# A new order of the weights, paced loads, and y summed to 64 rows in a one-layer transformer kernel

## What was changed

- Pieces 0 and 1 are loaded and split in halves, interleaved with the tiles of x.
- In the order of the pieces the K/V weights of A and B come ahead of the queries of C, A and B. The events follow: pairs 2 to 5 are worked on after the last K/V projection.
- Piece 10 is loaded ahead of the bias rows; the split that the use of the second D key weight sets off, and the event `gates`, come later.
- Pieces 11 to 21 wait until piece number (p - 9) has been used.
- y = x + mix @ w_out is summed to 64 rows when it leaves PSUM, in two VectorE steps with a ScalarE copy beside the first. Its squares are summed by ScalarE, and it is turned by transposes. `gu_rows` is treated alike, by ScalarE and VectorE.
- The residual is no longer put into PSUM by TensorE, but added by VectorE at the end.

```diff
+AHEAD = 8
...
-    order += [("k", GROUP_C, 0), ("v", GROUP_C, 0)] + [("q", GROUP_C, half) for half in range(2)]
-    for g in (GROUP_A, GROUP_B):
-        order += [(kind, g, part) for kind in "kvq" for part in range(2)]
+    order += [("k", GROUP_C, 0), ("v", GROUP_C, 0)]
+    order += [(kind, g, part) for kind, g in (("k", GROUP_A), ("v", GROUP_A), ("k", GROUP_B), ("q", GROUP_C), ("v", GROUP_B),
+                                              ("q", GROUP_A), ("q", GROUP_B)) for part in range(2)]
...
+PACED = range(11, PIECE_AT["out", 0, 0])
...
+    for k, half in ((0, 0), (2, 0), (3, 1), (5, 1)):
+        step("split_first", 0 if k in (0, 3) else 1, half)
+        for x in {0: (0, 1), 2: (2,), 3: (3, 4), 5: (5, 6, 7)}[k]:
+            step("split_x", x)
...
-    use("k", GROUP_D, 1)
     job("project_v", GROUP_D, 2)
...
     for t in range(NT):
         step("drain_v", GROUP_D, t)
+    use("k", GROUP_D, 1)
...
+    project_q(GROUP_D)
     step("gates")
-    project_q(GROUP_D)
...
+    project_v(GROUP_A, (2, 3))
+    project_k(GROUP_B, 0)
+    turn_mix(GROUP_D)
+    project_k(GROUP_B, 1)
+    project_q(GROUP_C)
+    project_v(GROUP_B, (0, 1))
+    turn_q(GROUP_C)
+    project_v(GROUP_B, (2, 3))
+
+    project_q(GROUP_A)
+    scores(2)
+    scores(3)
+    turn_q(GROUP_A)
+    project_q(GROUP_B)
+    scores(4)
     turn(2)
+    turn(3)
+    scores(5)
+    step("load_x_rows")
     values(2)
+    turn_q(GROUP_B)
+    turn(4)
     values(3)
...
             def load(p):
                 slot, held = SLOT_OF[p]
+                if p in PACED:
+                    sp.wait_ge(pieces_used, p - AHEAD)
...
-            for p in (8, 9):
+            for p in (8, 9, 10):
                 load(p)
             sp.wait_ge(squares_added, 1)
...
# ScalarE
+                elif e[0] == "add_x":
+                    half = e[1]
+                    act.wait_ge(*y_done(half))
+                    act.activation(y_high[:, half * SEQ:(half + 1) * SEQ], ps[OWN:P, SCORE + half, :],
+                                   ACT.Copy).then_inc(y_high_ready, 1)
...
-                    act.activation(gu_rows[:, c % 2, :], bank_of(what), ACT.Copy, scale=rstd_y[:]).then_inc(gu_rows_ready, 1)
+                    act.activation(gu_high(c), bank_of(what)[OWN:P, :], ACT.Copy, scale=rstd_y[:]).then_inc(gu_high_ready, 1)
...
# VectorE
-                    dve.tensor_tensor(y[:, cols], ps[:, SCORE + half, :], x_rows[:, cols], ALU.add).then_inc(y_ready, 1)
+                    dve.tensor_tensor(y[:, cols], ps[0:OWN, SCORE + half, :], x_rows[:, cols], ALU.add).then_inc(y_low_ready, 1)
+                    dve.wait_ge(y_high_ready, half + 1)
+                    dve.wait_ge(y_low_ready, half + 1)
+                    dve.tensor_tensor(y[:, cols], y[:, cols], y_high[:, cols], ALU.add).then_inc(y_ready, 1)
...
+                elif e[0] == "drain_gu":
+                    c = e[1]
+                    dve.wait_ge(gu_high_ready, c + 1)
...
+                    dve.scalar_tensor_tensor(gu_rows[:, c % 2, :], bank_of(("gate_up", c, 0))[0:OWN, :], rstd_y[:],
+                                             gu_high(c), ALU.mult, ALU.add).then_inc(gu_rows_ready, 1)
...
+                    dve.tensor_tensor(z[:, cols], ps[0:OWN, SCORE + half, :], y[:, cols], ALU.add).then_inc(z_low_added, 1)
...
# TensorE
-                        mm = pe.matmul(y_bank(half)[:, k % 4 * OWN:(k % 4 + 1) * OWN], y[:, k * P:(k + 1) * P], constant("sum_halves"),
-                                       start=True, stop=True)
+                        mm = pe.transpose(y_bank(half)[:, k % 4 * OWN:(k % 4 + 1) * OWN], y[:, k * P:(k + 1) * P],
+                                          ident[0:OWN, 0:OWN])
...
-                elif e[0] == "row_norm_y":
-                    pe.wait_ge(y_squared, 2)
-                    for k in range(NK):
-                        mm = pe.matmul(ps[:, VALUE, 0:1], y_squares[:, k, :], ones,
-                                       start=k == 0, stop=k == NK - 1)
-                    mm.then_inc(y_sums_done, 1)
...
-                        mm = pe.matmul(gate_bank(c)[:, b, :], gu_rows[:, c % 2, b * P:(b + 1) * P], constant("sum_halves"),
-                                       start=True, stop=True)
+                        mm = pe.transpose(gate_bank(c)[:, b, :], gu_rows[:, c % 2, b * P:(b + 1) * P], ident[0:OWN, 0:OWN])
...
-                elif e[0] == "residual":
-
-                    pe.wait_ge(y_ready, 2)
-                    for half in range(2):
-                        pe.matmul(ps[:, SCORE + half, :], ident, y[:, half * SEQ:(half + 1) * SEQ], start=True, stop=False)
```

More of the change, by code:

```diff
@@ L155, in split @@
         free(slot_of[p][0], p)
+    used_in_order = []
     def used(p):
+        used_in_order.append(p)
         if not is_split(p):
@@ L218, in out @@
             step("out", n, half)
[L221 to L226, removed]
+    for k, half in ((0, 0), (2, 0), (3, 1), (5, 1)):
+        step("split_first", 0 if k in (0, 3) else 1, half)
+        for x in {0: (0, 1), 2: (2,), 3: (3, 4), 5: (5, 6, 7)}[k]:
+            step("split_x", x)
+    for p in range(2):
+        free(slot_of[p][0], p)
     for a in range(2):
@@ L260, in plan @@
     step("decay")
-    project_q(GROUP_C)
+    project_k(GROUP_A, 0)
     job("turn_vc")
     step("drain_turned_vc")
-    project_k(GROUP_A, 0)
     scores(0)
-    turn_q(GROUP_C)
+    project_k(GROUP_A, 1)
     scores(1)
-    project_k(GROUP_A, 1)
     turn(0)
-    scores(2)
     project_v(GROUP_A, (0,))
@@ L273, in plan @@
     turn(1)
-    scores(3)
     project_v(GROUP_A, (1,))
     values(1)
+    project_v(GROUP_A, (2, 3))
[12 more added lines that the diff above has]
+    scores(4)
     turn(2)
-    project_v(GROUP_A, (2,))
+    turn(3)
+    scores(5)
+    step("load_x_rows")
     values(2)
-    turn(3)
-    project_v(GROUP_A, (3,))
-    turn_mix(GROUP_D)
+    turn_q(GROUP_B)
+    turn(4)
     values(3)
[L284 to L297, removed]
+    scores(6)
+    turn(5)
     values(4)
[L299 to L302, removed]
     scores(7)
@@ L305, in plan @@
         free(s, "scores")
+    turn_mix(GROUP_C)
     turn(6)
[L307 to L310, removed]
+    values(5)
+    out(0)
+    use("out", 0, 0)
     turn(7)
     values(6)
-    out(2)
-    use("out", 2, 0)
+    out(1)
+    use("out", 1, 0)
     values(7)
@@ L317, in plan @@
         free(s, "values")
-    for n in range(3, 6):
+    turn_mix(GROUP_A)
+    for n in range(2, 6):
         out(n)
@@ L328, in plan @@
         step("keep_y", half)
-    step("square_y")
+    step("row_norm_y")
     for n in (6, 7):
@@ L339, in plan @@
             if part == CHUNK_PIECES - 1:
-                if c == 0:
-                    step("row_norm_y")
                 step("drain_gu", c)
@@ L348, in plan @@
             step("gate", c - 1)
-    step("residual")
     step("turn_gu", CHUNKS - 1)
@@ L363, in plan @@
     assert [p for p in range(len(PIECES)) if WIDTHS[p] > NK * P and slot_of[p][0] >= RAW] == []
+    assert used_in_order == sorted(used_in_order)
     return events, jobs, slot_of
@@ L386, in band_constants @@
     return onehot, add
-CONSTS = {"ident": P, "sum_halves": OWN, "sum_halves_back": OWN, "own_rows": P, "ones": 1, "pick": 2 * P}
+CONSTS = {"ident": P, "sum_halves_back": OWN, "own_rows": P, "ones": 1, "pick": 2 * P}
 CONST_AT = dict(zip(CONSTS, np.cumsum([0] + list(CONSTS.values())).tolist()))
@@ L398, in matrix_constants @@
         "ident": np.eye(P),
-        "sum_halves": p[:, None] % OWN == i,
         "sum_halves_back": p[:, None] % OWN == OWN - 1 - i,
@@ L416, in hybrid_layer @@
     EVENTS, JOBS, SLOT_OF = plan()
-    LANDED_AT = [sum(slot == SLOT_OF[p][0] for slot, _ in SLOT_OF[:p + 1]) for p in range(len(PIECES))]
+    LANDED_AT = [sum(slot == SLOT_OF[p][0] for slot, _ in SLOT_OF[2:p + 1]) for p in range(len(PIECES))]
     JOB_ORDER = list(JOBS)
@@ L461, in hybrid_layer @@
         g_rstd = sb("g_rstd", [OWN, 4])
-        mean_y = sb("mean_y", [P, 1])
-        rstd_y = sb("rstd_y", [P, 1])
+        y_sums = sb("y_sums", [OWN, 2])
+        y_part = sb("y_part", [OWN, 1])
+        mean_y = sb("mean_y", [OWN, 1])
+        rstd_y = sb("rstd_y", [OWN, 1])
         z_squares = sb("z_squares", [OWN, 2])
@@ L482, in hybrid_layer @@
         decay = mix[0:HEADS_D, 0:SEQ]
[L484 to L487, removed]
+        y = keys_flat[0:OWN, 0:D_MODEL]
+        x_rows = keys_flat[0:OWN, D_MODEL:2 * D_MODEL]
+        gain_rows = x_rows
+        y_high = mix
+        z_low = (h2[0:OWN].rearrange("p k t -> p (k t)"), mix_turned[0:OWN].rearrange("p k t -> p (k t)"))
         late = [buf[:, i * NK * P:(i + 1) * NK * P] for buf, parts in ((flat(bias, P, 6 * SEQ), BIAS_SLOTS),
@@ L490, in hybrid_layer @@
         z = mix
-        y_squares = q_turned
-        gu_rows = q_turned[:].rearrange("p (b k) t -> p b (k t)", b=2)
+        gu_rows = q_turned[0:OWN].rearrange("p (b k) t -> p b (k t)", b=2)
         x_own_turned = h2
@@ L506, in hybrid_layer @@
```

(115 more changed lines are left out.)

## The computation

```python
h = rmsnorm(x, norm1_g)                       # x: 1 x 512 x 1024
qa, ka, va, qb, kb, vb, qc, kc, vc, qd, kd, vd, fd = split(h @ w_in)
o_a = dilated_mixture(qa, ka, va, table_a)    # 4 heads of 64 in each group
o_b = moba_attn(qb, kb, vb, table_b)          # at 512 rows: causal attention with a bias
o_c = banded_attn(qc, kc, vc, ...)            # window 128, 2 K/V heads, a sink
o_d = forgetting_attn(qd, kd, vd, log_sigmoid(fd + f_bias))
mix = concatenate([o_a, o_b, o_c, o_d])
x = x + group_rmsnorm(mix, mix_norm_g) @ w_out            # 1024 x 1024
h = rmsnorm(x, norm2_g)
x = x + (silu(h @ w_gate) * (h @ w_up)) @ w_down          # 1024 x 2816, 2816 x 1024
return rmsnorm(x, final_g)
```

## The kernel as it stood

| | |
|---|---|
| time, median of 3 runs | 243.14 us (241.56 to 250.35) |
| time of the profiled execution | 239.2 us |
| span of its slowest core | 237.4 us (cores: 231.7 to 237.4) |
| TensorE matmul busy | 211.7 us, 89% |
| ScalarE, VectorE, GpSimd busy | 72.1, 51.8, 16.5 us |
| moved by DMA | 55.73 MB, mean 235 GB/s |
| chain that ended last | TensorE 71%, DMA 14%, ScalarE 4%, issue on the load queue 4% |

### One profiled run, no edit

The page is one execution under the profiler, slowest core; times in us unless marked ns, Lnnn a source line. Parts: engine busy times, 40 slices in busy tenths (PEclk is TensorE's granted clock), DMA queues, the critical chain, the costliest instruction groups (busy, mean ns, idle before and its releaser), DMA issues.

```text
span 237.4 us, 3002 instructions; the slowest of 8 cores (231.7 to 237.4 us)
## 1 busy us (share of the span) xinstructions
PE 211.7 (89%) x1152; PEld 135.2 (57%) x1152; DVE 51.8 (22%) x105; ACT 72.1 (30%) x144; POOL 16.5 (7%) x28
## 2 busy tenths in 40 slices
PE   7679999059899999999999689999999999999970
PEld 3268688028675899878988454554444354544320
DVE  1484320073645141101120220300000000000022
ACT  3559220082705064610024451213221131200031
POOL 1001017500000001010000001000000000000001
PEclk9979999758998899999999999999999999999998
DMA  5999589999999020070001999999999999999921
GB/s 143 282 311 307 172 200 190 255 310 350 353 334 342 34 90 0 3 265 0 3 0 21 312 289 335 336 345 340 356 323 282 343 354 340 324 305 355 351 93 44
DMA packets 17005, 55.73 MB, mean 235 GB/s; under 512 B 2216, under 2 KB 2472, under 8 KB 16992
## 3 DMA queue, kind: packets, MB, share of 16 engines
q1 hardware_dynamic: 16832, 55.02, 72.7%
q10 hardware_dynamic: 160, 0.52, 0.8%
HBM read 55.25 MB, written 0.29 MB: 234 GB/s over the span
## 4 chain that ended last, share of the span: by engine, by line
PE 71%; DMA 14%; ACT 4%; SPq 4%; DVE 2%; issue 2%; POOL 0%; DVEq 0%; POOLq 0%; ACTq 0%
PE ps L1062 26%; PE ps L1054 10%; PE ps L1056 9%; PE ps L1055 9%; DMA bias<-in_weights 7%; DMA raw<-in_weights 6%; PE ps L1258 5%; SPq L732 3%; PE ps L1203 3%; PE ps L1180 2%; ACT w_hi L793 1%; PE ps L1192 1%; PE ps L1212 1%; PE ps L1183 1%; PE ps L1233 1%
## 5 line engine op out<-in xcount | busy, mean ns | idle before, releaser
L1054 PE MATMUL ps<-h,w_hi 128*128 128x512 f32 (+1 forms) x64 | 25.6, 401 | 4.1 <-DVE h L924 3.2
L1054 PE MATMUL ps<-w_hi,h 128*128 128x256 f32 (+1 forms) x96 | 28.5, 297 | 0.0
L1062 PE MATMUL ps<-raw,h 128*64 128x512 f32 (+1 forms) x148 | 28.4, 525 | 0.0
L1055 PE MATMUL ps<-w_lo,h 128*128 128x256 f32 (+1 forms) x96 | 27.0, 282 | 0.0
L1056 PE MATMUL ps<-w_hi,h 128*128 128x256 f32 (+1 forms) x96 | 27.0, 281 | 0.0
L793 ACT ACTIVATE w_hi<-raw 128x1024 fp32r<-128x1024 f32 (+1 forms) x14 | 14.7, 1063 | 37.5 <-DMA raw<-in_weights 22.8
L676 DVE TENSOR_TENSOR w_lo<-raw,w_hi 128x1024 fp32r<-128x1024 f32 (+1 forms) x14 | 17.1, 1227 | 36.7 <-ACT w_hi L793 36.7
L1055 PE MATMUL ps<-h,w_hi 128*128 128x512 f32 (+1 forms) x64 | 24.6, 384 | 0.0
L1056 PE MATMUL ps<-h,w_lo 128*128 128x512 f32 (+1 forms) x64 | 24.6, 384 | 0.0
L1062 PE MATMUL ps<-more,hidden 128*64 128x512 f32 x72 | 19.1, 596 | 0.0
L1054 PEld LDWEIGHTS ps<-w_hi,h 128*128 128x128 f32 x96 | 18.1, 188 | 1.3 <-issue 1.1
(11 more groups left out here) (122 smaller groups left out, 224.3 us busy)
## 6 DMA issues: line engine op xcount, KB each, us to landing
raw<-in_weights SPq DMA_DIRECT2D x52, 512.0 KB, 15.1
more<-in_weights SPq DMA_DIRECT2D x36, 512.0 KB, 18.8
raw<-in_x_turned SPq DMA_DIRECT2D x8, 256.0 KB, 8.7
bias<-in_weights SPq DMA_DIRECT2D x4, 512.0 KB, 18.2
raw<-in_weights SPq DMA_DIRECT2D x2, 520.0 KB, 9.3
bias<-bias_rows SPq DMA_DIRECT2D x8, 128.0 KB, 3.7
vals<-in_weights SPq DMA_DIRECT2D x2, 512.0 KB, 18.8
const<-in_consts SPq DMA_DIRECT2D x1, 320.5 KB, 9.9
```

What stands on the lines that cost most here:

```text
L1054: pe.matmul(bank, a[0], b[0], start=first, stop=False)
L1055: pe.matmul(bank, a[0], b[1], start=False, stop=False)
L1062: return pe.matmul(bank[half, :], rows, w, start=first and k < 2, stop=k >= count - 2)
```

## Expected

The prediction took TensorE's path to set the end, with loads done some 10 us ahead. Its terms, -9.5 - 1.5 - 7.3 + 3 + 0.5 = -14.8, took 243.1 to about 228 us, range 221 to 235.

## Timing with the edit

Run time went down by 5.1%.

The changed kernel takes 229.7 us (median, 229.26 to 231.04). The kernel before took 246.3 us beside it (median of 241.56, 243.14, 249.45 and 250.35). The ratio of the two is 0.949, with a 95% interval of 0.937 to 0.961. On another chip, later, the same pair gave 227.0 and 242.1 us, a ratio of 0.939 (0.931 to 0.947). The kernel before spreads more from run to run (239.9 to 250.4), so ratios carry further here than single times.

The account below looks back on a forecast made before the run.

Parts of the forecast that it names:

- The hole at the start: TensorE's wait ahead of the gates, behind ScalarE and a late K weight: 9.5 us off, plus 1.5 from halved first weights.
- The tail: TensorE's feed-forward stretch at the end: dropped row-norm and residual products and turnings made transposes take off 7.3 us net.
- The order: K/V weights ahead of other work: 18 slots free some 23 us earlier, loads end near 201, TensorE's own work not shortened.
- The softmax chains: Chains of six pairs, with less projection work to hide behind: 3 us of added waits.
- Pacing: Holding back loads early on: costs nothing, since these loads only fill slots that are not read for long.
- The strongest way to the other side: Held-back loads leave slots short when K/V ends, loads set the end again: 244 us; slower by over 2% given 0.02.

## Review

### Why the time was right and the account of it was not

**The main cause.** Two limits stood level before the change, and the kernel is faster because the change moved both. The first is the stream of weights. Eighteen of 39 slots lie under the K/V buffers and come free only when the last K/V weight is used; until then the loads stand nearly still, and from there they run at full share (322 to 335 GB/s). K/V ended at 125.0 us before and at 108.1 after, and the last weight landed at 225.4 and at 214.9 (means over the cores). It landed later after the restart than before (106.8 us against 100.4), since 62 pieces were left instead of 60 and some earlier ones were still on their way. The second limit is TensorE, which reached its first feed-forward product at 151.9 us before and at 142.0 after, mostly because its waits from 24 to 60 us fell from 8.4 to 1.9.

With TensorE's shorter tail alone (64-row sums turned by transposes, no row-norm products, the residual on VectorE) neither moved, and the kernel took 241.85 us against 241.71: nothing gained. With everything but the shorter tail in place it took 230.3 us, against 241.7 before. With 11.3 MB of the changed kernel's weights left out, cores at full clock had spans of 213 to 215 us instead of 221 to 227, so there the stream does set the end. In the first profile of the changed kernel the four cores at full clock ended with a landing and the four at 0.81 to 0.82 with TensorE's products; in the second all eight ended with a landing. What lighter loads would do to the kernel before was not tried; that its two limits were level rests on three things: the first of these runs, six of its eight cores ending with a landing, and the last stage (the products with w_down), which took 21.0 us in the mean over the cores where TensorE without any wait for a landing needs 20.1.

By ratios to the kernel before, the gain splits into 2.1% for the start (halved first weights, a K weight issued earlier and split later, queries ahead of the gates: 236.66 beside 242.06 us), 2.6% more for the order (0.979 to 0.953) and 0.4 to 1.4% more for the tail (0.953 to 0.949 in one pair of measurements and 0.939 in the other), or some 5, 6 and 1 to 3 us. The last two steps compare runs on different chips, and the gain of the tail is not clear of the noise. The traces point the same way: the last feed-forward product ended at 227.4 us before, at 224.3 with the start alone, at 217.7 with all but the tail, and at 217.5 and 215.1 in the two profiles of the changed kernel (means over the cores).

**The sum was right.** The forecast was 228 us in a range of 221 to 235, and 229.7 was measured. As a ratio it was 0.939 (14.8 of 243.1 us), and 0.949 and 0.939 were measured. Three of its terms were not right; their errors cancelled, which is luck.

**The hole at the start was oversized, and it needed the order.** It was taken that TensorE would win back the whole 9.5 us in which ScalarE was held by a late K weight, and 1.5 more from halved first weights, 11 in all. The start alone brought 5.4 us. On its slowest core three new waits of 2.3, 2.1 and 1.9 us stood in the same stretch, behind ScalarE and VectorE, which drain keys and queries there, and the granted clock from 62 to 78 us was 0.77 instead of 0.91. Over the cores the waits from 24 to 60 us fell from 8.4 to 5.1 us, and only with the new order, in which the queries of C come behind the K weights of B, to 1.9. ScalarE is still held there, for 4.2 us, by a weight that is issued behind the bias rows, and the first scores wait 2.0. The waits ahead of 24 us fell by 0.6 to 1.2 us and not 1.5.

**The tail was taken for the limit, and this step failed.** The forecast put 7.3 us on the path for TensorE's saved products. The saving is there: a chunk's turning costs 0.39 us instead of 1.03. At full clock TensorE needs 43.6 us from the first feed-forward product to the first product with w_down, where it needed 54.3. But before the change six of the eight cores already ended with the landing of a weight: loads and TensorE both ran full from 151 to 208 us, and a TensorE that is never idle was read as the only limit. Alone, the shorter tail gave a ratio of 1.000. Once the order had moved the supply forward it gave 1 to 3 us: the products with w_down, 21.0 us before, took 28.9 in the mean in the second profile of the changed kernel, and on its slowest core 8.5 us were waits for a landing.

**The order was given the wrong role, and this step failed too.** It was said to take nothing off TensorE and to cost 3 us in bare softmax chains, with the loads ending near 201 us, 10 ahead of TensorE. In the mean over the cores TensorE waited 12.2 us in all up to its first feed-forward product with the start alone, and 7.1 with the order as well: a gain of 5 and no cost. The loads ended at 213.6 us on a core at full clock, so they set the end again. Of the 12.6 us beyond 201, 3.1 are K/V, which ended at 107.1 us there and not at 104. The rest is the stream, which took 106.6 us and not 97: it had to move 33.8 MB and not 32.5, since the ends of three earlier pieces and some 0.6 MB that are no weights ran on it too (an estimated 4 us), and it moved them at 317 GB/s over the whole stretch and not at the 335 of one full window (an estimated 6 us). The Trainium skill, in the page "Perfetto Trace Analysis", section "Roofline", gives 358 GB/s as a core's share of memory bandwidth when both cores of a pair draw on it. By that rule 322 to 335 GB/s is 90 to 94% of the share, and no order of the queue can make the stream much faster. The runs agree for long stretches, where the kernels that load all weights show 321 to 338 GB/s from 145 to 195 us, and not for short ones: one slice of 5.7 us of the changed kernel shows 368.

**The softmax chains** did not cost the 3 us that were put down for them. Between the end of K/V and the first feed-forward product TensorE is idle 4.4 us of 34 in the changed kernel, 1.6 of them waits for y, which belong to the tail. It was 3.1 us of 26 before, and it is 2.0 to 2.8 us of 34 with all but the tail.

**Pacing** was said to cost nothing. Without it the ratio to the kernel before was 0.935, with it 0.939, and the intervals overlap. As many pieces had been issued when K/V ended either way, but with pacing two to five of them were still landing, and the last weight landed some 2 us later after that point (106.8 or 105.9 us against 104.5). The strongest way to the other side was that paced loads leave the slots short at that point and the kernel stays at 244 us. Of this only a trace came about: the loads did set the end again on the cores at full clock, but with the last landing 10 us earlier than before.

### What to carry to other kernels

When TensorE is never idle and the loads are at full share in the same stretch, two limits are level: shortening one alone buys little or nothing (here nothing), and a change has to move both. For the loads, count from the moment at which the stream can restart: all bytes left, with those of pieces that are still on their way, at the rate of a whole stream and not of its best window. Look for the event that frees buffers, and put whatever does not need the blocked buffers behind it.

### What the runs showed of the hardware

TensorE's granted clock in the dense feed-forward stretch was not the same for all cores of one execution. In the first profile of the changed kernel cores 0, 1, 6 and 7 were granted 0.81 to 0.82 from 145 to 195 us, between the two levels of 1.2 and 2.4 GHz, and the other four 1.00; products that take 3.58 us at full clock took 4.36. In the second profile all eight had 1.00. The four kernels with the shorter tail showed such losses in that stretch in four of five profiles (0.81 to 0.98 on the cores concerned), the kernel before and the two other kernels with the old tail in none of three. That alone would suggest that the denser tail draws the loss on. But two of those three lost clock later: with all but the tail every core fell to 0.81 between 204 and 207 us, with the start alone between 208 and 213 us, while the kernel before kept 1.00 to the end of its products. The slowest core of the first of them, from 195 us on:

```profile
195.00:221.00 26.00, 25.51 (x110) 11.19 (x108) 1.26 (x3) 2.29 (x5) 0.00 (x0) 0.89 0.68 217
```

So a loss does not need the shorter tail, and what sets it off stays open. It moved the time of the chip little: the slowest core of the first profile, at 0.83 from 143 to 195 us, had a span of 227.8 us, and the slowest at full clock 226.5. Another execution of that kernel, with no core under 0.965 in the mean, took 229.3 us, against 229.6 for the profiled one.
